# Causal mask and probability transposes of an attention stage in tiles of 64 rows

### What is the reference?

```python
def forgetting_attention(q, k, v, log_f):
    # q, k, v: (B, S=1024, H=8, Dh=64); c = cumsum(log_f), blocks of 128 queries
    logits = einsum('bhqd,bkhd->bhqk', q_i, k) * Dh ** -0.5
    logits = logits + c_i[..., :, None] - c_t[..., None, :]
    logits = where(key_pos[None, :] <= q_pos[:, None], logits, -inf)
    w = softmax(logits, axis=-1)
    return einsum('bhqk,bkhd->bqhd', w, v)
...
x = x + concat(rmsnorm(attn), rmsnorm(s5_mixer(u))) @ w_out
x = x + moe_ffn(rmsnorm(x))            # top 4 of 32 experts: most of the time
x = x + sigmoid(rmsnorm(x) @ w_ple_gate) * (p @ w_ple_proj)
```

### What does the change do?

The mask's product becomes two products for each head, over the 64 rows that the head's scores used: first the queries 0 to 63 of the block, then 64 to 127. Each block of probabilities is turned in two halves: queries 0 to 63 into bank 4, queries 64 to 127 into bank 5. A part of a tile is now both heads (i below 4) or one head (i of 4 or more), and ScalarE and VectorE each copy their bank once for each part. Turning a part waits for both banks at its start. The table of constants grows from 522 to 906 columns.

```diff
-def turn_groups(i):
-    return [(0, 0), (1, 0)] if i < 4 else [(0, 0), (0, 1), (1, 1), (1, 0)]
+def turn_parts(i):
+    return [(0, 1)] if i < 4 else [(0,), (1,)]
...
-        ident_b = sb("ident_b", [P, P], BF16)
-        mask_qk = sb("mask_qk", [P, P], BF16)
+        diag_b = sb("diag_b", [P, 4, P], BF16)
...
-                for j, (a_, c) in enumerate(turn_groups(i)):
-                    if j % 2 == 0:
-                        n = min(4, i + 1 - 4 * c)
-                        act.wait_ge(S("tr_mm"), 2 * UNITS[s] + j + 1)
-                        a.activation(probT[:, s % 2, a_, 4 * c:4 * c + n, :], ps[:, 4, 0:n * P].rearrange("p (k q) -> p k q", q=P),
-                                     ACT.Copy).then_inc(S("ta_evac"), 1)
+                for part, heads in enumerate(turn_parts(i)):
+                    n = i + 1
+                    act.wait_ge(S("tr_mm"), 2 * (UNITS[s] + part) + 1)
+                    a.activation(probT[:, s % 2, heads[0]:heads[-1] + 1, 0:n, 0:DH],
+                                 ps[:, 4, 0:len(heads) * n * DH].rearrange("p (a k q) -> p a k q", q=DH, k=n),
+                                 ACT.Copy).then_inc(S("ta_evac"), 1)
...
-            v.tensor_copy(ident_b[:, :], ident)
-            link(v.tensor_copy(mask_qk[:, :], mask_f[:, :]))
+            link(v.tensor_copy(diag_b[:, :, :], diag_f[:, :, :]))
...
+                for part, heads in enumerate(turn_parts(i)):
+                    n = i + 1
+                    dve.wait_ge(S("tr_mm"), 2 * (UNITS[s] + part) + 2)
+                    v.tensor_copy(probT[:, s % 2, heads[0]:heads[-1] + 1, 0:n, DH:P],
+                                  ps[:, 5, 0:len(heads) * n * DH].rearrange("p (a k q) -> p a k q", q=DH, k=n)).then_inc(S("tb_evac"), 1)
...
                     if diag:
-                        for a_ in range(2):
-                            ins = m.matmul(ps[:, 2 * (un % 2) + a_, w - P:w], ident_b[:, :], mask_qk[:, :], start=False, stop=True)
+                        for part in range(2):
+                            for a_ in range(2):
+                                r = slice(DH * a_, DH * a_ + DH)
+                                ins = m.matmul(ps[:, 2 * (un % 2) + a_, w - P:w], diag_b[r, part, :], diag_b[r, 2 + part, :],
+                                               start=False, stop=(part == 1))
...
             def turn_probs(s, part):
-                for j, (a_, c) in enumerate(turn_groups(i)):
-                    if j // 2 != part:
-                        continue
-                    n = min(4, i + 1 - 4 * c)
-                    before = UNITS[s] + part
-                    pe.wait_ge(S("pn_ready"), 2 * s + 1 + a_)
-                    if before:
-                        pe.wait_ge(S("tb_evac" if j % 2 else "ta_evac"), before)
-                    for k in range(n):
-                        ins = m.transpose(ps[:, 4 + j % 2, k * P:k * P + P], scores_of(s)[:, a_, (4 * c + k) * P:(4 * c + k) * P + P], ident)
-                    ins.then_inc(S("tr_mm"), 1)
+                if part >= len(turn_parts(i)):
+                    return
+                heads = turn_parts(i)[part]
+                unit = UNITS[s] + part
+                pe.wait_ge(S("pn_ready"), 2 * s + 1 + heads[-1])
+                if unit:
+                    pe.wait_ge(S("ta_evac"), unit)
+                    pe.wait_ge(S("tb_evac"), unit)
+                blocks = [(a_, k) for a_ in heads for k in range(i + 1)]
+                for n, (a_, k) in enumerate(blocks):
+                    for hf in (0, 1):
+                        r = slice(DH * hf, DH * hf + DH)
+                        ins = m.transpose(ps[:, 4 + hf, DH * n:DH * n + DH], scores_of(s)[r, a_, k * P:k * P + P], ident[r, r])
+                        if n == len(blocks) - 1:
+                            ins.then_inc(S("tr_mm"), 1)
```

More of the change, by code:

```diff
@@ L94 @@
 O_ID, O_TRI, O_IOTA, O_PIDX, O_TID, O_QD, O_MA = 0, 128, 256, 384, 385, 393, 394
-N_CONST = 522
+N_CONST = 906
 PROJ = ([("u", t) for t in range(8)] + [("v", t) for t in range(8)] + [("f", n) for n in range(2)]
@@ L239, in build @@
         phi_i = at("phi_i", [P, GB, NCH], F32, o); o += 2048
-        mask_f = at("mask_f", [P, P], F32, o)
+        diag_f = at("diag_f", [P, 4, P], F32, o)
         v_r = at("v_r", [P, GB, NCH], F32, o); o += 2048
@@ L507, in _ @@
             pool.dma_start(cst[:, :], consts[:, 0:O_MA]).then_inc(S("small_ld"), 16)
-            pool.dma_start(mask_f[:, :], consts[:, O_MA:N_CONST]).then_inc(S("small_ld"), 16)
+            pool.dma_start(diag_f[:, :, :], consts[:, O_MA:N_CONST].rearrange("p (m j) -> p m j", j=P)).then_inc(S("small_ld"), 16)
             pool.dma_start(bf[:, :], b_f).then_inc(S("small_ld"), 16)
@@ L1141, in _ @@
             dve.wait_ge(S("small_ld"), 80)
-            v.tensor_copy(ident_b[:, :], ident)
-            dve.wait_ge(S("par_ld"), 16)
-            dve.wait_ge(S("small_ld"), 80)
-            link(v.tensor_copy(mask_qk[:, :], mask_f[:, :]))
+            link(v.tensor_copy(diag_b[:, :, :], diag_f[:, :, :]))
             angles()
@@ L1213, in turned_second @@
                     dve.wait_ge(S("pv_mm"), s - 1)
-                for j, (a_, c) in enumerate(turn_groups(i)):
-                    if j % 2:
-                        n = min(4, i + 1 - 4 * c)
-                        dve.wait_ge(S("tr_mm"), 2 * UNITS[s] + j + 1)
-                        v.tensor_copy(probT[:, s % 2, a_, 4 * c:4 * c + n, :],
-                                      ps[:, 5, 0:n * P].rearrange("p (k q) -> p k q", q=P)).then_inc(S("tb_evac"), 1)
+                for part, heads in enumerate(turn_parts(i)):
[3 more added lines that the diff above has]
+                                  ps[:, 5, 0:len(heads) * n * DH].rearrange("p (a k q) -> p a k q", q=DH, k=n)).then_inc(S("tb_evac"), 1)
             def heads_out(s):
@@ L2073, in shape_constants @@
     c[:, O_TRI:O_TRI + P] = (i[:, None] < i[None, :])
-    c[:, O_MA:O_MA + P] = np.where(i[None, :] <= i[:, None], 0.0, FAR)
+    mask = np.where(i[None, :] <= i[:, None], 0.0, FAR)
+    for half in range(2):
+        rows = DH * half + i % DH
+        c[:, O_MA + P * half:O_MA + P * half + P] = (i[None, :] == rows[:, None])
+        c[:, O_MA + P * (2 + half):O_MA + P * (3 + half)] = mask[rows]
     c[:, O_IOTA:O_IOTA + P] = np.arange(P)
```

### What does the profiler show before the change?

The page is one execution under the profiler, slowest core; times in us unless marked ns, Lnnn a source line. Parts: engine busy times, 40 slices in busy tenths (PEclk is TensorE's granted clock), DMA queues, the critical chain, the costliest instruction groups (busy, mean ns, idle before and its releaser), DMA issues.

```text
span 2150.9 us, 56778 instructions
## 1 busy us (share of the span) xinstructions
PE 2107.4 (98%) x23498; PEld 1751.3 (81%) x23498; DVE 1014.2 (47%) x2158; ACT 369.9 (17%) x768; POOL 601.2 (28%) x905
## 2 busy tenths in 40 slices
PE   9999999999899999999999999899999999999998
PEld 7545566544488999999999999899999999999443
DVE  4665467534854545454444442442223333343474
ACT  3120166501411101010000000010000000000444
POOL 0456578300133131313122121142112222222420
PEclk9999999999899999999999999999999999999999
DMA  5100011512299999999999995797667888885741
GB/s 212 45 27 6 6 60 39 193 57 71 103 380 416 418 416 419 416 377 376 345 350 352 337 330 208 282 407 269 232 232 253 300 315 302 306 316 199 253 157 40
DMA packets 101821, 528.25 MB, mean 246 GB/s; under 512 B 22328, under 2 KB 26216, under 8 KB 49616
## 3 DMA queue, kind: packets, MB, share of 16 engines
q1 hardware_dynamic: 76896, 465.58, 57.3%
q0 software_dynamic: 24816, 61.12, 8.2%
HBM read 496.06 MB, written 27.30 MB: 243 GB/s over the span
## 4 chain that ended last, share of the span: by engine, by line
PE 91%; DVE 3%; issue 2%; ACT 2%; DMA 1%; POOL 1%; POOLq 0%; DVEq 0%; SPq 0%; ACTq 0%
PE ps L1981 23%; PE ps L1978 20%; PE ps L1996 19%; PE ps L1704 5%; PE ps L2056 3%; PE ps L2009 3%; PE ps L1809 3%; PE ps L1693 3%; PE ps L1816 2%; PE ps L1723 1%; PE ps L1757 1%; PE ps L1655 1%; PE ps L1789 1%; PE ps L1688 1%; PE ps L1741 1%
## 5 line engine op out<-in xcount | busy, mean ns | idle before, releaser
L1981 PE MATMUL ps<-xT,wg 128*64 128x108 f32 (+5 forms) x10752 | 505.2, 257 | 9.9 <-issue 6.5
L1981 PEld LDWEIGHTS ps<-xT,wg 128*64 128x64 f32 x10752 | 501.6, 138 | 13.7 <-issue 13.7
L1978 PE MATMUL ps<-xT,wg 128*128 128x144 f32 (+5 forms) x3072 | 429.7, 303 | 0.0
L1978 PEld LDWEIGHTS ps<-xT,wg 128*128 128x128 f32 x3072 | 426.6, 190 | 2.1 <-issue 0.6
L1996 PE MATMUL ps<-actT,wd 128*64 128x108 f32 (+9 forms) x5376 | 410.6, 274 | 0.0
L1996 PEld LDWEIGHTS ps<-actT,wd 128*64 128x64 f32 (+1 forms) x5376 | 406.4, 152 | 1.0 <-issue 0.2
L1510 DVE TENSOR_SCALAR gb<-ps,bcur 128x256 f32<-128x256 f32 x264 | 127.8, 484 | 470.2 <-PE ps L1978 244.7
L922 ACT ACTIVATE sg<-gb 128x256 f32<-128x256 f32 x264 | 110.0, 417 | 1211.2 <-DVE gb L1510 1211.2
L639 POOL DMA_INDIRECT xg<-normalised_rows,rowc x184 | 178.5, 970 | 74.0 <-issue 45.7
L669 POOL COPY rowc<-rowq 128x8 uint32 (+1 forms) x34 | 6.5, 192 | 584.0 <-DVE xT L1475 581.6
L1523 DVE STREAM_TRANSPOSE yb<-ps 128x1024 f32<-128x1024 f32 x27 | 33.7, 1250 | 288.1 <-PE ps L1996 288.1
(11 more groups left out here) (416 smaller groups left out, 2005.9 us busy)
## 6 DMA issues: line engine op xcount, KB each, us to landing
wg<-in_w_gu SPq DMA_DIRECT2D x264, 1024.0 KB, 7.4
wd<-in_w_dn SPq DMA_DIRECT2D x132, 1024.0 KB, 8.0
expert_rows<-yb POOLq DMA_DIRECT2D x60, 128.0 KB, 6.0
expert_rows<-yb POOLq DMA_DIRECT2D x28, 160.0 KB, 5.3
hT<-in_x_cm SPq DMA_DIRECT2D x8, 512.0 KB, 8.6
cumb<-gate_sums SPq DMA_DIRECT2D x4, 1024.0 KB, 4.6
x<-in_x_tm SPq DMA_DIRECT2D x1, 4096.0 KB, 13.9
wout<-in_w_out SPq DMA_DIRECT2D x1, 4096.0 KB, 21.1
```

The source lines that it names most:

```text
L1978: ins = m.matmul(ps[:, f % 2, g_ * W:g_ * W + w], wg[:, f, k, g_, :], xT[:, k, 0:w], start=(k == 0), stop=(k == KT - 1))
L1981: ins = m.matmul(ps[c:c + 64, f % 2, g_ * W:g_ * W + w], wg[:, f, k, g_, c:c + 64], xT[:, k, 0:w], start=(k == 0), stop=(k == KT - 1))
```

### How long did it take before?

| what | value |
|---|---|
| median time | 2148.88 us |
| the profiled execution's own span | 2150.9 us |
| TensorE matmul busy over the span | 2107.4 us (98%) |
| share of the chain that ended last: PE | 91% |
| tiles of attention, of the scores' start to the last values | about 268 to 398 us |
| in that stretch: PE, DVE, ACT, POOL busy | 122.17, 92.78, 79.22, 99.28 us of 130 |
| mean granted TensorE clock | 0.991 |

### What happened to the run time?

About level: a run takes 0.33% more time than it did.

The kernel with the change takes 2157.82 us (median of six runs, 2154.82 to 2159.16) against 2150.46 us for the kernel before on the same chips: a ratio of 1.0033, 95% interval 1.0022 to 1.0043. It is slower by about 7 us. The forecast was 2142 us.

The account below looks back on a forecast made before the run. The prediction took TensorE to set the pace where the change acts; from 2148.9 us it took off 7 for transposes and 5 for the mask and added 5 for the joint wait, giving 2142 us, range 2128 to 2152.

Parts of the forecast that it names:

- The transposes' gain: Turning probabilities in attention: a pair of half-block transposes takes 0.075 us instead of 0.10 us a block, about 7 us gained.
- Its example: 64-row products with 128 columns in the earlier trace, 32 in 1.99 us, read as 0.12 us for a pair.
- What TensorE saves mostly moves the end: In attention TensorE, busy 19.12 of 20 us, sets the pace, so its savings mostly shorten the kernel if others keep up.
- The joint wait: Second part of 16 large tiles waits for both banks, ending some 0.3 us later; with later copy engines, 5 us lost.
- The mask: Mask product after the scores: loader idle 13.1 us before 24 loads, of which 5 us of real pause would go.
- The other side: Slower case: transposes stay 0.10 us a pair, mask pause stays, both-bank wait costs 0.5 us in 16 tiles; 2157 us; slower 0.12.

### Why was the prediction wrong?

The forecast was 2142 us, faster by 7; measured were 2157.82 us, slower by 7 (ratio 1.0033, interval 1.0022 to 1.0043).

**The main cause.** After the change the two half-block transposes of a block go to two PSUM banks side by side, so each part of a tile fills both banks together, and the next part starts only when ScalarE has copied the one and VectorE the other. VectorE's copy is queued in program order behind the reciprocal and two gated minima of later tiles, and these wait for ScalarE's exponential. Before, four transposes ran under that copy. Now TensorE stands idle: its idle time before transposes rose from 6.6 to 24.9 us, 18.1 us of it until VectorE's copy, more than the 13.5 us by which the transposes' busy time fell. Two runs show it. With the same transposes and banks, but VectorE's copy of the first part moved ahead of the reciprocal and the minima, the kernel took 2143.71 us (ratio 0.9962 to the kernel before). With the halves turned one after the other, each behind its own bank's copy, it took 2148.60 us (0.9993), although its transposes took 44.7 us instead of 29.7. In the first of these runs the order on VectorE is all that changed.

**The transposes' gain: right in kind, undersized.** The prediction counted 0.075 us for a pair of halves instead of 0.10 us for a block, 7 us in all. Busy time fell from 43.2 to 29.7 us, 13.5 us. A run of eight blocks took 0.71 us instead of 1.04. Its example was read one step wrong: the 32 records in 1.99 us are 16 fp32 products of two records each, so a pair of products took 0.25 us and a pair of records 0.12. That the halves run side by side holds all the same, as records of 128-row products with as many columns took twice as long in the same trace, 16 in 2.00 us:

```profile
270.87 2.00 PE L1642 MATMUL ps<-toep,ugT 128*128 128x128 f32 x16
```

**"What TensorE saves mostly moves the end": this step failed.** The prediction held that TensorE sets the pace in this stage, so that its savings shorten the kernel, and read this from busy shares: 19.12 of 20 us for TensorE, 14.98 for VectorE. In the stage after, TensorE is busy 111 of 137 us and VectorE 93, and neither is full. What binds is a loop: ScalarE's exponential, VectorE's reciprocal, minima and copy, then TensorE's next part. The trace of before had a sign of it: in a tile of eight blocks the last four transposes waited 0.17 us for VectorE's copy, right behind a wait of 0.71 us for ScalarE's, so at this place TensorE was already held up by the copies. With VectorE's copy moved ahead the stage took 126.1 us and the kernel gained 7.6 us: about half of what the transposes lost in busy time moved the end, once the copy was in time. The trace of before also had the order on VectorE (reciprocal at 343.49 us, copy at 344.56), which the prediction did not look at.

**The joint wait: named, and its cost in the whole change undersized; this term failed too.** Turning a part now waits for both banks at its start. The prediction took off 5 us for this, 0.3 us in each of 16 large tiles. In a tile of eight blocks the second part's wait was 2.17 us instead of 0.71 and 0.17, and over all tiles the idle time before transposes grew by 18.3 us. With the joint wait alone put into the kernel before, the kernel took 2152.88 us against 2151.30 (ratio 1.0009, interval 1.0000 to 1.0019), and the stage of its trace 135.3 us against 130.7: by itself it costs no more than the 5 us counted. It becomes large with the other half of the change: both banks are filled at the same time, and no transposes are left to run under the late copy. The prediction summed the parts one by one, and the cost lies in the two together.

The Trainium skill, "PSUM — Partial Sum Buffer", section "PSUM bank collisions raise a hardware error", says that two engines may not touch the same bank and partitions at once. The Trainium skill, "TensorEngine Tiling (Array Packing)", section "Gotcha 1: PSUM Pressure", adds that different row tiles write to different banks. By these two, a part whose halves are turned side by side needs both banks free at its start. No run here put the two halves into one bank, so that rule itself isn't shown. Its section "PSUM Bottleneck" warns that tiling speeds up TensorE and not the copies out of PSUM. The trace agrees: the transposes' busy time fell by 13.5 us, while VectorE and ScalarE were busy for the same 93 and 78 to 79 us in the stage.

**The mask: 5 us were counted, none came.** With the mask in 64-row products alone the kernel took 2151.56 us against 2150.94 (ratio 1.0005, interval 0.9995 to 1.0015). The loader's idle time at the mask halved from 13.1 to 6.3 us, but in a tile of eight blocks the time from the first product of scores to the first transpose stayed (0.97 us before, 0.96 with the mask alone). The prediction took the loader's idle time for a pause of TensorE's; what was gained ahead of the mask was lost between the mask and the transposes. With the turning alone in halves the kernel took 2158.12 us (1.0042), the whole loss.

**The clock.** The prediction had no term for it. The stage had 17.1 us at 1.2 GHz instead of 3.4 us; one such stretch begins at about 348.8 us, soon after an idle time of 2.17 us that ended at 348.05. With idle products filling the waits, the granted clock was 1.00 from 290 us on instead of 0.95, and the kernel took 2156.18 us, still a ratio of 1.0026 (interval 1.0016 to 1.0036). With the halves turned one after the other the stage had the same 17.1 us at half clock, and the kernel was level with that of before. So the clock is not the cause; what it costs here is not shown, as the 1.6 us that came back lie within the spread of the runs. The Trainium skill, "TensorE: Matmul & The Clock Gate", section "A second HAM failure mode: psum-queue depth-cycling", describes TensorE idling briefly between groups of products as it cycles through PSUM banks, and its clock going to and fro for that. This trace agrees, with four stretches at half clock where there was one; the other runs agree only in part, as the idle time before transposes was 12.6 us with the joint wait alone and 10.0 us with the halves one after the other, and the half clock 3.4 and 17.1 us.

**The other side.** The prediction's strongest way to a slower kernel gave 2157 us and so came within 1 us of the time, by luck: it had transposes stay at 0.10 us a block, no gain at the mask, and a joint wait of 0.5 us in each of 16 large tiles. The mask indeed gave nothing, but the transposes did become faster, and the idle time grew by 18.3 us and not by 8.

What stays open is the share of each in the loss: the joint wait, the joint filling and the clock act together, and the runs do not add up to 7 us. The kernel before was not run with VectorE's copy moved ahead, so what this order would give without the change is open as well.

### What carries over to other kernels?

When an engine is made faster by a change that also ties two buffers together, ask which engine frees each buffer and what stands ahead of that instruction in its queue; a copy behind work for later tiles is only harmless while the fast engine has other work for that time. A busy share of 96% (19.12 of 20 us) is no proof of a bound: look at what each wait in the step would be if the busy engine were done sooner. After such a change reorder the queues: here moving VectorE's first copy ahead in each large tile turned a loss of 7 us into a gain of 7.6.

### What did the runs show of the hardware?

Transposes of 64 rows and 64 moving columns in the two halves of the array took about 0.07 us a pair: 16 took 0.71 us and 8 took 0.44 us in the run with VectorE's copy ahead, a difference of 0.27 us for four pairs. The 128-row transposes needed 0.10 us a block. The loads of 64 rows by 128 columns did not hold them at the old pace.

In that trace:

```profile
345.13 0.44 PE L1747 MATMUL ps<-cst,sc 64*128 64x64 f32 x8
```

Weights of fp32 took 138 ns to load for a half-block transpose and 187 ns for a product of scores with the same 64 rows and 128 columns:

```profile
L1742 PEld LDWEIGHTS ps<-cst,sc x576: 134/138/227, 276.6 to 402.4; 64*128 64x128 f32 x192
```

```profile
L1717 PEld LDWEIGHTS ps<-kA,qA x192: 182/187/334, 267.4 to 386.8; 64*128 64x128 f32 x192
```

The first is of the kernel after, the second of the kernel with the halves one after the other; each gives least, median and most ns.

Time at half clock did not go with the loss: with the halves turned one after the other the stage had as much of it as the kernel after, 17.1 us, and the kernel was level with the kernel before.
